# The order of the attention units: long and short in turn, in place of all short ones first

### What is the reference?

```python
for layer in range(2):
    mod = silu(c) @ ada_w[layer] + ada_b[layer]          # 6 x 1024: shift, scale, gate, twice
    mod_c = silu(c_ctx) @ ada_w[layer] + ada_b[layer]
    hx = rms_norm(x, norm1_g[layer]) * (1 + sc1) + sh1
    hc = rms_norm(ctx, norm1_g[layer]) * (1 + csc1) + csh1
    yx, yc = windowed_gqa(hx, hc, ...) if layer == 0 else hgrn2_bidir(hx, hc, ...)
    x = x + g1 * yx
    x = x + g2 * conv_glu(rms_norm(x, norm2_g[layer]) * (1 + sc2) + sh2, ...)
    ...                                                  # the same for ctx, but not in layer 1

# windowed_gqa, for a block of 128 queries and one key/value head (4 query heads):
#   a block of x sees keys of x within 128 positions, and all 256 context keys
#   a block of the context sees the 256 context keys only
s = concat([where(valid, q @ kx.T * scale, -inf), q @ kc.T * scale], -1)
p = softmax(concat([s, sink], -1))[..., :-1]
o = p[..., :nx] @ vx + p[..., nx:] @ vc
y = o @ w_out
```

### What does the change do?

One line. `XT` is 2 and `NT` is 4, `XS` is 0 and 1, `NKV` is 4.

```diff
-        ATT0 = [(t, g) for t in (*range(XT, NT), *XS) for g in range(NKV)]
+        ATT0 = [(t + v, g) for t in XS for g in range(NKV) for v in (0, XT)]
```

### Where does the old version spend its time?

The page is one execution under the profiler, slowest core; times in us unless marked ns, Lnnn a source line. Parts: engine busy times, 40 slices in busy tenths (PEclk is TensorE's granted clock), DMA queues, the critical chain, the costliest instruction groups (busy, mean ns, idle before and its releaser), DMA issues.

```text
span 2435.0 us, 32307 instructions
## 1 busy us (share of the span) xinstructions
PE 2299.1 (94%) x13342; PEld 1514.5 (62%) x13342; DVE 949.6 (39%) x1584; ACT 747.7 (31%) x1113; POOL 69.3 (3%) x60
## 2 busy tenths in 40 slices
PE   5999899999999999999999899999999999999997
PEld 3944687787788899899798786333333333333332
DVE  4478543444143458666454655111111111111112
ACT  4366442333124433355345652111111111111101
POOL 0000000000000135000000000000000000000000
PEclk8999999999999999999999999999999999999999
DMA  9278135332222331245563168999999999999996
GB/s 347 70 277 242 35 122 197 115 104 104 87 104 70 104 105 36 90 153 176 187 220 127 54 181 345 398 428 428 429 428 429 428 429 428 429 428 429 428 429 289
DMA packets 142483, 603.14 MB, mean 248 GB/s; under 512 B 6720, under 2 KB 52032, under 8 KB 117664
## 3 DMA queue, kind: packets, MB, share of 16 engines
q1 hardware_dynamic: 142368, 601.52, 63.2%
HBM read 600.44 MB, written 1.05 MB: 247 GB/s over the span
## 4 chain that ended last, share of the span: by engine, by line
PE 76%; DMA 12%; DVE 5%; ACT 5%; issue 1%; POOL 0%; SPq 0%; DVEq 0%; ACTq 0%; POOLq 0%
PE bank L1054 74%; DMA arena<-in_w_up 5%; DMA ring<-in_w_up 5%; DMA ring<-in_ada_w 1%; PE bank L1281 1%; ACT arena L2387 1%; ACT w_high L2227 0%; DVE hw_low L2780 0%; ACT arena L2296 0%; ACT wide_p L2284 0%; PE bank L1702 0%; POOL arena L931 0%; DVE arena L2716 0%; DMA ring<-in_ffn_w_up 0%; ACT hw_high L2064 0%
## 5 line engine op out<-in xcount | busy, mean ns | idle before, releaser
L1054 PE MATMUL bank<-arena 128*64 128x512 f32 (+7 forms) x2256 | 442.1, 511 | 38.2 <-ACTq L792 21.6
L1054 PE MATMUL bank<-hT_high,w_split 128*128 128x512 f32 (+1 forms) x1408 | 345.7, 337 | 3.6 <-DVE hT_low L2458 3.6
L1054 PEld LDWEIGHTS bank<-arena 128*64 128x64 f32 (+2 forms) x2256 | 173.6, 156 | 275.2 <-issue 200.4
L1054 PE MATMUL bank<-ring,arena 128*64 128x512 f32 (+1 forms) x1248 | 301.5, 598 | 19.3 <-ACT arena L2387 11.8
L1054 PEld LDWEIGHTS bank<-hT_high,w_split 128*128 128x128 f32 x1408 | 242.1, 190 | 35.1 <-issue 4.1
L1054 PE MATMUL bank<-hT_low,w_split 128*128 128x512 f32 (+1 forms) x704 | 236.6, 336 | 0.0
L3156 DVE TENSOR_SCALAR arena<-bank 128x512 f32<-128x512 f32 x32 | 22.1, 692 | 542.6 <-PE bank L1054 542.4
L1054 PEld LDWEIGHTS bank<-ring,arena 128*64 128x64 f32 (+1 forms) x1248 | 99.9, 142 | 205.7 <-issue 182.3
L1054 PE MATMUL bank<-freed_w,arena 128*64 128x512 f32 x768 | 170.3, 595 | 6.0 <-ACT arena L2387 5.5
L1054 PEld LDWEIGHTS bank<-hT_low,w_split 128*128 128x128 f32 x704 | 133.6, 190 | 13.8 <-issue 0.2
L1054 PEld LDWEIGHTS bank<-freed_w,arena 128*64 128x64 f32 x768 | 53.4, 137 | 115.9 <-issue 104.2
(11 more groups left out here) (420 smaller groups left out, 3946.3 us busy)
## 6 DMA issues: line engine op xcount, KB each, us to landing
ring<-in_ada_w SPq DMA_DIRECT2D x24, 2048.0 KB, 8.3
ring<-in_w_gate SPq DMA_DIRECT2D x24, 2048.0 KB, 24.5
arena<-in_w_up SPq DMA_DIRECT2D x24, 2048.0 KB, 27.5
ring<-in_w_down SPq DMA_DIRECT2D x24, 2048.0 KB, 28.9
arena<-in_w_down SPq DMA_DIRECT2D x24, 2048.0 KB, 28.1
ring<-in_w_up SPq DMA_DIRECT2D x24, 2048.0 KB, 26.0
arena<-in_w_gate SPq DMA_DIRECT2D x24, 2048.0 KB, 25.1
ring<-in_ffn_w_up SPq DMA_DIRECT2D x42, 1024.0 KB, 7.8
```

The lines of the kernel that those rows point to most:

```text
L1054: return pe.matmul(o, l, r, start=start, stop=stop)
```

### How long did it take before?

| | |
|---|---|
| median of 3 runs | 2429.98 us (2429.1 to 2431.84) |
| the profiled execution | 2437.23 us, its span 2435.0 us |
| mean granted clock of TensorE | 0.982 |
| busy: TensorE, VectorE, ScalarE, GpSimd | 2299.1, 949.6, 747.7, 69.3 us |
| the first attention, from its first scores to the out projection | 132.44 to 278.92 us of the span |

### What was expected?

TensorE was taken to bound both long and short steps. Start +0.3, short steps +1.2, block 14 +2.7, end -3.5 and clock +2.8 made +3.4 us on 2429.98, so 2433.4 us, range 2429 to 2438.

### Faster or slower?

The kernel needs nearly the same time, 0.18% more.

The median of 19 runs is 2435.75 us after the change and 2431.08 for 19 runs before, measured side by side: a ratio of 1.0018, 95% interval [1.0012, 1.0025], so the change costs 3 to 6 us, 4.67 by the medians. The forecast was +3.4. Of the 2.35 us between 2433.4 and 2435.75, 1.10 is the base: 19 runs of before have a median of 2431.08 where the 3 that the prediction went by had 2429.98.

What follows compares the result with a forecast made beforehand.

Steps and rivals of the forecast that it cites:

- The start and the steady pair: First scores long, start +0.3 us; four short steps each wait 0.29 for exponentials, +1.2; a pair takes 16.07.
- VectorE's longer chain in a short step: Short step's VectorE chain grows to about 6.6 us, caught up in the long step; taken as nothing.
- Block 14: TensorE waits 3.06 us for this block's load, whose shared slot frees late; listed as +2.7 us.
- the upper bound, 4: Block 14's wait would be 4 us if the out unit's transfer still runs.
- The lower bound, 2.5: Block 14's wait would be 2.5 us if the load is as quick as its bytes at 400 GB/s.
- The clock: Half clock for 3.4 us at each of the two new waits, 1.4 us lost each, +2.8 in both.
- The end: Last steps to the out projection: the wait of 5.18 us falls to 3.3; listed as -3.5 us.
- X: The end of block 14, forecast at 252.4 us, from which the last steps are counted.
- Rival 1: Slower: half clock lasts 6.8 us at both new waits, 2.8 lost at each; +6.2, 2436.2 us; chance 0.28.
- Rival 2: Faster: interleaving removes the middle waits, 3.8 us, and the load comes in time; -5.8, 2424.2 us; chance 0.07.
- Rival 3: Milder: clock holds at one or both waits, or load comes sooner; +0.6 to +2.0, some 2431.5 us; chance 0.10.

Runs made afterwards that it cites:

- e8: The changed kernel with the alternation begun by a short unit, loads unchanged; stage 150.47 us, ratio to the kernel before 1.0021.
- e1: The changed kernel with the second out-weight unit loaded behind block 15 instead of block 13; stage 145.58 us, ratio to the kernel before 0.9992.
- e4: The changed kernel with five unused TensorE products ahead of block 14's wait for its load; stage 148.89 us, ratio to the kernel before 1.0013.
- e5: The changed kernel with the later second out load and five unused TensorE products in step 16's wait; stage 144.48 us, ratio to before 0.9996.
- e2: The kernel before with only the second out-weight unit loaded behind block 15 instead of block 13; stage 146.08 us, ratio 0.9993.
- e9: The changed kernel with the later second out load and the out-weight splittings put where engines wait; stage 141.22 us, ratio to before 0.9980.
- e6: The changed kernel with the later second out load and out-weight splittings moved to steps 12 and 14; stage 147.66 us, ratio to before 1.0003.

### Why was the prediction right, by its steps?

Four points of the span, counted from the first scores, show where the sum was right:

| from the first scores to | predicted, us | measured, us |
|---|---|---|
| the third unit's scores (13.18 before) | 14.4 | 14.46 |
| the scores of step 14 | 112.06 | 111.66 |
| the end of block 14, half clock included | 121.4 | 121.95 |
| the out projection | 149.9 | 150.83 |

The errors have both signs: at the scores of step 14 the stage is 0.40 us ahead of the forecast; block 14 then takes 0.95 more than forecast, and the end 0.38 more. That the sum came out 0.93 too low and not 1.33 is luck: the pairs had been priced too dear.

*The start and the steady pair.* +1.28 at the third unit's scores where I took 1.2. The short step's wait for the exponentials was 0.23 where I worked out 0.29; it is there four times, as said, and absent in the two steps behind a gate block. A short step grew by 0.13 (6.10 to 6.23) where I took 0.29, so a pair is 15.91 in place of 16.07, and the 1.2 us of the sum for the short steps were some 0.5. VectorE's longer chain in a short step cost nothing, as taken, and the 0.33 of the long step stayed.

*Block 14.* The mechanism was as forecast and its price too low: 3.74 in place of 3.06. What stood between the last use of the slot and the next need was right to a tenth. The step that failed is "SP has nothing else queued there (the pieces of the second out unit are issued by then, about 238)". They were issued but not landed: the transfer had 1.5 us to go, and the load took 8.74 in place of 8.04. I had this as the upper bound, 4, and the row that decides wasn't read: the issue of the out unit, 10.61 us ahead of the load in before, with steps of long units between, and 9.75 in after. e8 (8.02 ahead, load 10.58) and e1 (no out unit ahead, no wait) show that transfer and slot are the cause. The late slot is the larger part: by an estimate from these numbers (8.04 and 0.13 to the issue, less 5.2) an undisturbed load would still have left a wait of 3.0. The lower bound, 2.5, doesn't come out of its own terms: 2 MB at 400 GB/s take 5.2 us, which would leave a wait of 0.2, and the loads of e1 with nothing beside them show 7.8 to 8.0.

*The clock.* For block 14 the forecast of 3.4 us at half clock beginning where TensorE resumes was right (248.0 to 251.4), and so nearly was its price: 1.4 forecast, 1.75 by e4. Rival 1 said that from a wait of about 3.5 us on, between the 2.37 and the 5.18 of the earlier trace rows, the stretch is 6.8; the wait was 3.74 and the stretch 3.4, so the rows show no such threshold. At the end the stretch was 10.2 us, 265.1 to 275.3, for a wait of 2.37:

```profile
265.00:266.00 1.00, 0.63 (x4) 0.53 0.00 0
266.00:267.00 1.00, 0.66 (x3) 0.50 0.00 0
...
274.00:275.00 1.00, 1.00 (x6) 0.50 0.00 0
275.00:276.00 1.00, 0.86 (x6) 0.85 0.00 0
```

(Columns as for e5.) It began before the wait, between gaps of 1.00, 0.59 and 0.71 us, and the wait came inside it. That rival was wrong about why, and right that one of the two stretches would be long. That it cost no more than it did is told under the next step.

*The end.* From block 14's end, X, to the out projection I forecast 27.1 us, and 28.5 with the half clock; it took 28.88 (251.48 to 280.36). The points between are right to a tenth: the sums of unit 13 end at X+12.9 (264.37; forecast X+12.9), the first transposes of unit 14 start at X+14.9 (14.8), and the last sums of unit 14 go on at X+19.2 (19.2), since ScalarE sets that time. The wait ahead of these is 2.37 and not the 3.3 forecast only because the transposes ran at half clock, 1.97 in place of 1.09: the clock took its first 0.9 us out of a wait. What was too small is the clock's price behind it: 9.67 us from there (270.69) to the out projection, where e5 takes 7.85, so 1.8 lost and not 1.4.

*The rivals.* Rival 2, the interleaving, fell: block 14's wait grew, the 0.33 stayed in each long step, and even with the load moved (e1 against e2) the order is worth 0.5 us at most, inside the spread. The Trainium skill's rule in "Perfetto Trace Analysis", section Optimization Strategy, speaks of regimes with different contended engines; here TensorE bounds both, and the measured result agrees with the rows. Rival 3 fell: the clock fell at both places, and the load came later and not sooner. Rival 1, +6.2, lies just outside the interval of the times (2.9 to 6.1), so these alone hardly decide against it; the rows do, with 1.75 and 1.8 us lost where it took 2.8 at each wait.

*From the stage to the run.* +4.35 in the stage, +4.67 by the medians: as far as the medians tell, the shift reached the end. Two things stay open: what sets the length of a stretch at half clock (3.4, 6.8 and 10.2 us were seen), and why the steps around the first scores differ by some 0.65 us between executions of the new order. The clock there differs too: it is back 5.5 to 5.9 us behind the first scores in after, e1, e5 and e9, and 2.8 and 3.9 us behind them in e4 and e6, where it fell again at 143.7 and 145.6, for 3.4 us each.

### What carries over to other kernels?

When work is reordered and the loads are not, ask of each load when its slot comes free, what is between that and its need, and whether another transfer is still running then: issued is not landed. Room on an engine is a place in its instruction list: work goes into the gap where the engine waits, and not to the end of a step that has room on the whole (e6 lost 2 us by the one, e9 won 4 by the other). Before an order of work is judged, fix the load that stands in its way; here the place of one load in the list was all of the difference that could be measured, some 3.0 us of its wait by the slot and 0.7 by the transfer beside it, and 1.75 by the clock.

### What did the runs show that I had not expected?

The out unit's transfer keeps the DMA engines full (share 1.04 to 1.11 in after and e8) at 190 to 236 GB/s, about half of what block 14's load gets there (383 to 408) at a share of 1.02 to 1.06. Its eight pieces each fill 64 of the 128 partitions (the block's load is one piece over all); whether that is the reason, no run shows. A share of 1 doesn't tell how fast a transfer is, and a load that starts beside it took 0.70 us longer in after and 2.54 in e8.

The half clock can follow short gaps and not only one long wait: in e6, gaps of 1.25 and 0.57 us with 0.65 of work between them were followed by 6.8 us at half clock, which cost more than the gaps did (the turning, scores and transposes of step 14 took 7.15 us there, 244.60 to 251.75, and 3.93 in e1). But the same two gaps came again in step 15 of e6, and there the clock held until 268.5, behind one more of 0.92, so the gaps alone don't tell when it falls. And it ends sooner where TensorE is kept busy through the wait (3.4 us in e5, 10.2 in e1, on one and the same work).
